# Three x tiles side by side with a fourth tile bank, and decay, beta and root with tokens on the partitions

**Profiler page.** The page is one execution under the profiler, slowest core; times in us unless marked ns, Lnnn a source line. Parts: engine busy times, 40 slices in busy tenths (PEclk is TensorE's granted clock), DMA queues, the critical chain, the costliest instruction groups (busy, mean ns, idle before and its releaser), DMA issues.

```text
span 1024.3 us, 13749 instructions; the slowest of 8 cores (1014.2 to 1024.3 us)
## 1 busy us (share of the span) xinstructions
PE 856.0 (84%) x5674; PEld 462.0 (45%) x5674; DVE 393.7 (38%) x772; ACT 228.1 (22%) x349; POOL 25.9 (3%) x56
## 2 busy tenths in 40 slices
PE   6998999999989999999999998666666666666675
PEld 4676867765656666666745433111112111111122
DVE  5798576755755677676663201000000000000001
ACT  5641221212212453344233201111111100000000
POOL 3000000000000000000000000000000000000000
PEclk9999999999999999999999999999999999999999
DMA  8973377767667875756999999999999999999995
GB/s 252 275 226 104 93 212 199 191 209 198 164 182 200 232 211 169 212 164 204 298 335 336 311 317 336 341 337 338 331 339 336 332 343 339 335 338 330 335 341 187
DMA packets 65535, 269.73 MB, mean 263 GB/s; under 512 B 8632, under 2 KB 22968, under 8 KB 43840
## 3 DMA queue, kind: packets, MB, share of 16 engines
q1 hardware_dynamic: 64160, 264.64, 82.2%
q0 software_dynamic: 1312, 4.21, 1.0%
HBM read 264.09 MB, written 4.73 MB: 262 GB/s over the span
## 4 chain that ended last, share of the span: by engine, by line
PE 45%; DMA 43%; DVE 9%; issue 2%; ACT 1%; SPq 1%; DVEq 0%; ACTq 0%
PE ps L835 19%; DMA w_raw<-w_stream_in 15%; DMA w_more<-w_stream_in 14%; PE ps L859 12%; DMA w_early<-w_stream_in 6%; DMA w_late<-w_stream_in 6%; PE ps L876 5%; PE ps L881 4%; DVE y_t L1325 2%; DMA vs<-kv_scratch 2%; DVE w_lo L1316 1%; PE ps L867 1%; DVE act L1672 1%; DVE rstd L1685 1%; PE ps L1019 1%
## 5 line engine op out<-in xcount | busy, mean ns | idle before, releaser
L835 PE MATMUL ps<-act,w_hi 128*128 128x512 f32 x768 | 256.7, 416 | 16.2 <-DVE act L1672 9.2
L835 PEld LDWEIGHTS ps<-act,w_hi 128*128 128x128 f32 x768 | 142.0, 193 | 57.8 <-issue 18.5
L1652 DVE TENSOR_TENSOR x<-x,ps 128x256 f32<-128x256 f32 x8 | 3.4, 422 | 415.3 <-PE ps L876 415.3
L835 PE MATMUL ps<-act,w_lo 128*128 128x512 f32 x384 | 153.9, 401 | 0.0
L859 PE MATMUL ps<-w_more,gate 128*64 128x512 f32 x248 | 61.6, 605 | 32.0 <-DMA w_more<-w_stream_in 32.0
L859 PE MATMUL ps<-w_raw,own_f 128*64 128x512 f32 x352 | 85.4, 600 | 0.0
L835 PEld LDWEIGHTS ps<-act,w_lo 128*128 128x128 f32 x384 | 73.8, 192 | 16.9
L859 PE MATMUL ps<-w_more,u_f 128*64 128x512 f32 x216 | 52.5, 605 | 28.6 <-DMA w_more<-w_stream_in 28.5
L859 PE MATMUL ps<-w_raw,u_f 128*64 128x512 f32 x208 | 50.7, 604 | 30.2 <-DMA w_raw<-w_stream_in 30.2
L1316 DVE TENSOR_TENSOR w_lo<-w_raw,w_hi 128x1024 fp32r<-128x1024 f32 x45 | 55.0, 1223 | 38.0 <-ACT w_hi L1072 37.7
L859 PE MATMUL ps<-w_raw,gate 128*64 128x512 f32 x184 | 45.7, 604 | 21.4 <-DMA w_raw<-w_stream_in 21.4
(11 more groups left out here) (280 smaller groups left out, 991.6 us busy)
## 6 DMA issues: line engine op xcount, KB each, us to landing
w_more<-w_stream_in SPq DMA_DIRECT2D x75, 1024.0 KB, 9.3
w_raw<-w_stream_in SPq DMA_DIRECT2D x129, 512.0 KB, 7.5
w_raw<-w_stream_in SPq DMA_DIRECT2D x64, 1024.0 KB, 9.3
w_late<-w_stream_in SPq DMA_DIRECT2D x18, 1024.0 KB, 9.4
w_early<-w_stream_in SPq DMA_DIRECT2D x18, 512.0 KB, 6.0
w_early<-w_stream_in SPq DMA_DIRECT2D x9, 1024.0 KB, 9.5
kv_scratch<-s_t POOLq DMA_DIRECT2D x16, 256.0 KB, 6.4
x_raw<-x_t_in SPq DMA_DIRECT2D x3, 1024.0 KB, 13.5
```

Of the source, the lines that this page charges most:

```text
L835: mm = nc.tensor.matmul(ps[:, bank, :], wt[:, SPLIT_INDEX[n] % SPLIT, w], a[:, k, :], start=first and kk == 0 and i == 0, stop=last and kk ...
```

**Old kernel.**

| what | before |
| --- | --- |
| median of 3 runs | 1017.2 us (1015.82 to 1065.77) |
| the profiled execution, its own time | 1026.07 us |
| its span, slowest core | 1024.3 us (cores 1014.2 to 1024.3) |
| TensorE matmul busy | 856.0 us, 84% |
| VectorE busy | 393.7 us, 38% |
| ScalarE busy | 228.1 us, 22% |
| bytes moved by the DMA engines | 269.73 MB, mean 263 GB/s |
| chain that ended last | TensorE 45%, DMA 43%, VectorE 9% |

**Computes.**

```python
def hybrid_layer(x, ...):
    h = rms_norm(x, attn_norm)                       # x: (1, 512, 2048) f32
    qkv, z, a, b, xb, yb, gate_gdn, gate_lru = jnp.split(h @ w_in, offsets, axis=-1)
    # gated_deltanet_branch: causal conv + SiLU on q, k, v, L2-normalised q and k, then
    g = -jnp.exp(a_log) * jax.nn.softplus(a + dt_bias)
    beta = jax.nn.sigmoid(b)
    o_gdn = gated_delta_rule_chunked(q, k, v, g, beta)   # uses cumsum of g in each chunk
    o_gdn = rms_norm(o_gdn, norm_gain) * jax.nn.silu(z)
    # rglru_branch: causal conv, two block gates, associative scan over the positions
    o_lru = h_scan * jax.nn.gelu(yb)
    merged = sigmoid(gate_gdn) * (o_gdn @ w_branch_gdn) + sigmoid(gate_lru) * (o_lru @ w_branch_lru)
    x = x + merged @ w_out
    x = x + jnp.square(jax.nn.relu(rms_norm(x, mlp_norm) @ w_up)) @ w_down
    return rms_norm(x, final_norm)
```

**Patch.** The last three x tiles go through the channel blocks side by side (two before), half of g1 moves behind them, bank 3 is a fourth tile bank and the norm results share bank 7. The first l tile waits for the recurrence head by head. The root mean square is computed with tokens on the partitions (4 columns), its reciprocal is spread back over all partitions by four matmuls with the identity, and decay and beta are computed as 128 x (4 x 8) arrays; the running sum within a chunk becomes a matmul with the causal mask.

```diff
-TILE_BANKS = (0, 1, 6)
+TILE_BANKS = (0, 1, 6, 3)
-NORM_BANKS = (7, 3)
+NORM_BANKS = (7,)
...
-    ("x4 x5", "-g7 g0"),
-    ("x6 x7", "g1-"),
-    ("", "-g1 g2 g3 l0 l1 l2 l3"),
+    ("x4", "-g7"),
+    ("x5 x6 x7", "g0"),
+    ("", "g1 g2 g3 l0 l1 l2 l3"),
...
+ROWS_AFTER = 1
-LAST = (("x", 6), ("x", 7))
+LAST = (("x", 5), ("x", 6), ("x", 7))
...
-            put("norm", 0, end, (0, 6.0))
+            roots = put("norm", 0, end, (0, 6.0))
+            plan[roots[0] + ROWS_AFTER].append(("norm", 0, 2))
         if (kind, index) == ("k", 3):
-            for stage, offset in ((0, 0.5), (1, 2.0), (2, 4.0), (3, 6.0), (4, 8.0), (7, 13.0), (8, 18.0), (5, 22.0), (6, 26.0)):
+            for stage, offset in ((0, 0.5), (1, 2.0), (2, 4.0), (3, 6.0), (4, 8.0), (6, 13.0), (5, 15.0)):
...
 # TensorE
-                    if kind == "l":
-                        pe.wait_ge(lru_ready, HEADS)
+                if kind == "l" and index == 0:
+                    pe.wait_ge(lru_ready, k0 + 1)
...
-                        nc.tensor.matmul(ps[:, norm_bank("norm", 0), :], ones[:, :], sq_sum[:, :], start=True, stop=True)\
-                            .then_inc(x_ss_done, 1)
+                        for c in range(CHUNKS):
+                            mm_ss = nc.tensor.matmul(ps[:, norm_bank("norm", 0), c:c + 1], sq_sum[:, c * P:(c + 1) * P], ones[:, 0:1],
+                                                     start=True, stop=True)
+                        mm_ss.then_inc(x_ss_done, 1)
...
-                    for n in range(2):
-                        for c in range(CHUNKS):
-                            mm = nc.tensor.matmul(ps[:, norm_bank("decay", 6), (n * CHUNKS + c) * 16:(n * CHUNKS + c + 1) * 16],
-                                                  ab[:, 7 + n, c * P:(c + 1) * P], ident[0:16, 0:16],
-                                                  start=True, stop=True)
-                    mm.then_inc(ab_t, 1)
+                    nc.tensor.matmul(ps[:, norm_bank("decay", 6), 0:CHUNKS * HEADS], causal[:, :],
+                                     g_tok[:, :, :].rearrange("p h c -> p (h c)"), start=True, stop=True)
+                    nc.tensor.matmul(ps[0:CHUNKS * HEADS, norm_bank("decay", 6), P:2 * P], g_tok[:, :, :].rearrange("p h c -> p (h c)"),
+                                     causal[:, :], start=True, stop=True).then_inc(ab_t, 1)
+
+            def r_rows():
+                pe.wait_ge(const_ready, 2)
+                pe.wait_ge(r_tok_ready, 1)
+                for c in range(CHUNKS):
+                    mm = nc.tensor.matmul(ps[:, norm_bank("norm", 0), c * P:(c + 1) * P], r_tok[:, c:c + 1].to_broadcast([P, P]),
+                                          ident[:, :], start=True, stop=True)
+                mm.then_inc(r_rows_done, 1)
...
 # ScalarE
+                if s == 0 and r == 0:
+                    act.wait_ge(ab_parts_done, 1)
+                    act.wait_ge(own_ready, 1)
+                    run(ab_parts[:, :], ps[:, B_R, :], ACT.Copy).then_inc(ab_parts_ready, 1)
+                if s == 2:
+                    act.wait_ge(r_rows_done, 1)
+                    run(rstd[:, :], ps[:, norm_bank("norm", 0), :], ACT.Copy).then_inc(rstd_ready, 1)
...
 # VectorE
-                        nc.vector.reciprocal(rstd[:, :], rstd[:, :]).then_inc(rstd_ready, 1)
...
-                        tt(ab_parts[:, :], ps[:, B_R, :], rstd[:, :], ALU.mult).then_inc(ab_parts_ready, 1)
+                        nc.vector.reciprocal(r_tok[:, :], r_tok[:, :]).then_inc(r_tok_ready, 1)
...
-                    log1p_reciprocal(ab[:, 3, :], ab[:, 4, :], ab[:, 2, :])
-                if s == 7:
-                    log1p_sum(ab[:, 5, :], ab[:, 4, :], ab[:, 2, :])
...
-                if s == 8:
-                    for c in range(CHUNKS):
-                        cols = slice(c * P, (c + 1) * P)
-                        chain.then(nc.vector.tensor_tensor_scan(ab[:, 7, cols], ones[0:2 * HEADS, :], ab[:, 5, cols], 0.0,
-                                                                ALU.mult, ALU.add))
-                    ts(ab[:, 8, :], ab[:, 6, :], 0.5, 0.5, ALU.mult, ALU.add).then_inc(ab_dve, 1)
+                    log1p_reciprocal(soft[:, 2, :, :], soft[:, 3, :, :], soft[:, 1, :, :])
+                    log1p_sum(soft[:, 4, :, :], soft[:, 3, :, :], soft[:, 1, :, :])
```

More of the change, by code:

```diff
@@ L400, in build_program @@
         sq_sum = rstd
+        r_tok = sb("r_tok", [P, CHUNKS])
         r_own = sb("r_own", [P, 2, TO])
@@ L435, in build_program @@
                 with ExitStack() as early:
-                    ab = sb("ab", [2 * HEADS, 9, T], where=early)
-                    ab_par = sb("ab_par", [2 * HEADS, 4], where=early)
                     ab_parts = sb("ab_parts", [P, T], where=early)
+                    ab = sb("ab", [P, CHUNKS, 2 * HEADS], where=early)
+                    soft = sb("soft", [P, 5, CHUNKS, HEADS], where=early)
+                    g_tok = sb("g_tok", [P, HEADS, CHUNKS], where=early)
+                    g_rows = sb("g_rows", [HEADS * CHUNKS, P], where=early)
+                    ab_par = sb("ab_par", [P, 4, HEADS], where=early)
                 with ExitStack() as units:
@@ L477, in build_program @@
         root_ready, rstd_ready, r_own_ready = sem("root_ready"), sem("rstd_ready"), sem("r_own_ready")
+        r_tok_ready, r_rows_done = sem("r_tok_ready"), sem("r_rows_done")
         r_col_done, r_col_ready = sem("r_col_done"), sem("r_col_ready")
@@ L481, in build_program @@
         ab_act, ab_dve, ab_t, ab_tok = sem("ab_act"), sem("ab_dve"), sem("ab_t"), sem("ab_tok")
+        g_tok_ready, g_rows_ready = sem("g_tok_ready"), sem("g_rows_ready")
         g_stored = sem("g_stored")
@@ L488, in build_program @@
         kv_stored = [sem(f"kv_stored{k}") for k in range(S_RING)]
-        norm_free = [sem(f"norm_free{n}") for n in range(2)]
+        norm_free = [sem(f"norm_free{n}") for n in range(len(NORM_BANKS))]
         yq_ready, tq_ready, sqq_ready = sem("yq_ready"), sem("tq_ready"), sem("sqq_ready")
@@ L551, in norm_bank @@
         def norm_bank(*key):
-            return NORM_BANKS[NORM_USE[key] % 2]
+            return NORM_BANKS[NORM_USE[key] % len(NORM_BANKS)]
         def norm_done(engine, *key):
-            engine.sem_inc(norm_free[NORM_USE[key] % 2], 1)
+            engine.sem_inc(norm_free[NORM_USE[key] % len(NORM_BANKS)], 1)
         def done_wait(engine, n):
@@ L717, in _ @@
                         sp.wait_ge(ab_done, 1)
-                        sp.dma_start(ab_par[:, 0:2], ab_par_in).then_inc(ab_par_loaded, 16)
+                        sp.dma_start(ab_par[:, 0:2, :], ab_par_in.partition_broadcast(P)).then_inc(ab_par_loaded, 16)
                     elif job == "invert" and stage == 4 and index + 1 < UNITS:
@@ L784, in _ @@
                     if job == "decay" and stage == 5:
-                        pool.wait_ge(ab_dve, 4)
-                        pool.dma_start(g_dram, ab[0:HEADS, 7, :]).then_inc(g_stored, 16)
+                        pool.wait_ge(g_rows_ready, 1)
+                        pool.dma_start(g_dram.rearrange("h (c t) -> (h c) t", t=P), g_rows[:, :]).then_inc(g_stored, 16)
                     elif job == "conv" and stage == 6:
@@ L799, in norm_wait @@
                 use = NORM_USE[key]
-                if use >= 2:
-                    pe.wait_ge(norm_free[use % 2], use // 2)
+                if use >= len(NORM_BANKS):
+                    pe.wait_ge(norm_free[use % len(NORM_BANKS)], use // len(NORM_BANKS))
             def begin(n, j):
@@ L970, in decay_step @@
                     norm_wait("decay", 0)
-                    nc.tensor.matmul(ps[0:2 * HEADS, norm_bank("decay", 0), :], fold_ab[:, :], ab_parts[:, :],
-                                     start=True, stop=True).then_inc(ab_done, 1)
+                    for c in range(CHUNKS):
+                        mm = nc.tensor.matmul(ps[:, norm_bank("decay", 0), c * 16:(c + 1) * 16], ab_parts[:, c * P:(c + 1) * P],
+                                              fold_ab[:, :], start=True, stop=True)
+                    mm.then_inc(ab_done, 1)
                 elif s == 6:
-                    pe.wait_ge(ab_dve, 4)
+                    pe.wait_ge(masks_ready, 1)
+                    pe.wait_ge(g_tok_ready, 1)
                     norm_wait("decay", 6)
-                    for n in range(2):
-                        for c in range(CHUNKS):
-                            mm = nc.tensor.matmul(ps[:, norm_bank("decay", 6), (n * CHUNKS + c) * 16:(n * CHUNKS + c + 1) * 16],
-                                                  ab[:, 7 + n, c * P:(c + 1) * P], ident[0:16, 0:16],
-                                                  start=True, stop=True)
-                    mm.then_inc(ab_t, 1)
+                    nc.tensor.matmul(ps[:, norm_bank("decay", 6), 0:CHUNKS * HEADS], causal[:, :],
[5 more added lines that the diff above has]
+                pe.wait_ge(r_tok_ready, 1)
+                for c in range(CHUNKS):
```

(70 more changed lines are left out.)

**Effect.** New time over old: 0.9951, so close to no change.

| what | before | after |
| --- | --- | --- |
| median of the runs compared | 1017.25 us (8 runs) | 1012.44 us (8 runs, 1010.69 to 1014.31) |
| ratio of after to before | | 0.9951, 95% interval 0.9934 to 0.9968 |
| span of the profiled execution, slowest core | 1024.3 us | 1012.2 us (cores 1002.6 to 1012.2) |

The kernel became 4.8 us faster, half a per cent.

What follows compares the result with a forecast made beforehand. TensorE was taken to bound the kernel until about 490 us, then the DMA engines at about 340 GB/s. The terms summed as 6 - 1 + 2 - 1 = 6 us off 1017.2 us: 1011 us, range 1001 to 1020.

Steps and rivals of the forecast that it cites:

- First term: Decay and root, 80 to 100 us: tokens on partitions cut waits, transposes and clock dip; 6 us gained, minus 1 us.
- Second term: Order around the last x tiles: 4 us gained, 6 us lost to later slots, about 4 us back; net 2 us.
- Third term: One norm bank for two: each x tile's second gate matmul waits for ScalarE, 1 to 2 us lost.

**Why the prediction was right in its time and where its terms were off.**

**The main cause.** The kernel is faster because VectorE no longer runs long instructions over 512 elements in each partition, in the decay (16 partitions) and in the root (128), while TensorE waits for VectorE to split the next weights. TensorE waited three times for the low part of a weight from 50 to 130 us in the kernel before, 5.4 us in all; with the token layout alone it waits for none there. With the token layout alone, tiles and banks ordered as before, the kernel took 1009.41 us against 1016.68, ratio 0.9934. Operations of the old sizes added back into the decay of that kernel, with results that nothing uses, took nearly all of it away: ratio 0.9986. That run isn't a pure return of the old wait, though: 3.2 us of its waits are at the decay's own matmul, which has its result later, and 1.4 us at the low weights. In the trace the stretch from 80 to 100 us shows it directly: TensorE busy for 16.65 us of 20 before and 20.0 us after, its clock 0.83 in the second half before (that is, part of the stretch at 1.2 GHz after a stretch with pauses) and 1.00 after.

**The chain from there to the end.** It was foreseen that TensorE bounds the first half and the DMA engines, at about 340 GB/s, the second, so that time won before 490 us moves the whole full-rate stage. For the token layout this held: its last wide matmul starts on average 6.5 us earlier than with the banks alone changed, and it gained 6.7 us. For the order it did not: with order and banks alone the last wide matmul came on average 12.6 us earlier than before and the kernel was 2.6 us slower, since the transfers did not go on in step. With half of g1 moved behind the x tiles and nothing else, 3.5 MB less had landed by 500 us, and the kernel took 9.7 us more than with the banks alone.

The Trainium skill, "DMA: Bandwidth & Descriptors", section Specifications, gives about 358 GB/s as the limit of HBM for one core. The trace stays some 4 to 6% below it: 335 to 343 GB/s from 600 to 900 us at full share, over the kernels here.

**First term, decay and root: mechanism right, size too small.** The prediction counted 6 us gained less 1 us for the matmuls that spread the root, 5 us; measured alone it is 0.66%, 6.7 us. Two parts were missed. The root's own reciprocal, 3353 ns long in the trace of before, holds back a weight split too, and TensorE was busy for only 22.9 us of 25 from 50 to 75 us; it is 25.0 us now. And only 2 us were counted for the clock, where 0.93 over 50 us (75 to 125 us) is 3.5 us on the slowest core. One part was counted too high: 1.4 us for the small transposes less 1 us for the spreading. TensorE's small matmuls for root and decay are busy 4.1 us in all before (2.0 us of it the transposes) and 3.9 us after, 0.2 us saved, so the gain isn't TensorE's own work. Waits of 5.4 us, clock of 3.5 us and 0.2 us make 9.1 us, more than the 6.7 us measured; where the rest went wasn't settled. Nor is it settled how the gain divides: with the old sizes added back into the decay 0.14% was left, but that run added waits of its own, so this is no price for the root alone.

**Second term, the order: sign wrong, and this is the step that failed.** The prediction counted 4 us for an earlier end of the x tiles, minus 6 us for four pieces that are consumed later, plus 4 us for slots that open earlier: 2 us gained. Order and banks alone measured 1.0026, 2.6 us lost. Moving half of g1 behind the x tiles and nothing else cost 1.09%, 11 us, where the terms make 2 us. The 4 us for the earlier end were not too many as a time on TensorE: the last wide matmul starts 6.5 us earlier on average than with the banks alone (502.7 against 509.2 us). (The eight matmuls were taken at 0.25 us each, which is the share of one record; the trace has two for each, so they are 4 us, not 2.) But nothing of it reached the end, because the transfers fell behind by more than the 2.1 MB of the four pieces: 3.5 MB by 500 us, nearly all of it in the last 25 us, at a DMA share of 0.40 against 0.87. There the queue stood 12.0 us on each of the eight cores, against 0.9 to 1.7 us with the banks alone, before the load of a block of k and v that waits for the delta rule, with the weights behind it. The prediction priced the slots and had no term for this wait; that the wait, and not the slots, made the whole 10 us was read from the traces and not tested by a run. The rest of the new order gives back 1.0109 to 1.0026, about 8 us, twice the 4 us counted; its parts (three tiles side by side, the l tile's wait) weren't run apart. Putting half of g1 back into the changed order did not bring 10 us, but nothing (0.997 against 0.9951 for the whole change), so these two parts can't be summed as if each stood alone. Where exactly the last 2.6 us of the order lie was not settled by a run, but the traces point at the stretch just behind the last wide matmul. From 500 to 525 us, on the slowest core of each, with order and banks alone and with the banks alone:

```profile
500.00:525.00 25.00, 22.91 (x190) 10.90 (x190) 17.34 (x33) 15.27 (x21) 0.96 (x1) 1.00 0.89 289
500.00:525.00 25.00, 22.03 (x153) 14.15 (x152) 13.43 (x36) 6.11 (x11) 1.01 (x1) 1.00 1.00 322
```

The 33 GB/s are 0.8 MB in this window, which take 2.4 us at 340 GB/s. With the new order the queue stands 10.7 to 10.9 us at one ring slot there, on all eight cores (the longest such wait with the banks alone is 4.6 to 5.7 us). But only four of them, the slower ones, drop to 275 to 289 GB/s, so this wait isn't the whole of it.

**Third term, one norm bank: right to within the noise.** 1 to 2 us lost were counted; the banks alone measured 1.0006 (0.9994 to 1.0018), 0.6 us that can't be told from none. The waits of the gate matmuls are 1.6 us on the slowest core, but only two of the eight second gate matmuls wait.

**The sum.** 5 + 2 - 1 = 6 us were forecast and 4.8 us measured. The sum is right because errors cancel: 1.7 us too little for the token layout (6.7 against 5), and 3.6 us too much for order and banks together (1 us gained was forecast, 2.6 us lost were measured). That the total came within 1.2 us is in this part luck.

The Trainium skill, "VectorE: DVE Perf Modes", section "Why `tensor_reduce` can't reduce along partition axis", says that each of the 128 lanes is a pipeline of its own and that the engine streams along the free dimension. By that rule an operation on 16 partitions costs what it costs on 128, and the trace agrees: 3342 ns for the reciprocal of 16x512 and 3353 ns for that of 128x512. The Trainium skill, "VectorE: DVE Perf Modes", section "The TRN2 errata", gives (N + 151) / 0.96 ns for an add of two f32 tensors with N elements in each partition; an estimate from it is 691 ns for 512 elements and 191 ns for 32, and the traces show 680 and 192 ns for operations on two f32 tensors of these sizes.

**What to carry to other kernels.**

Arithmetic on VectorE costs by the elements in each partition (3342 ns for the reciprocal of 16x512, 3353 ns for 128x512, 353 ns for 128x32): turn it until the partitions are full, even if a matmul is needed to bring the result back, and do so first where that engine also feeds TensorE. Where a ring of weights sets the pace of the second half, judge an order by the bytes that have landed, and not by when the compute-heavy tiles end: here an end 6.5 us earlier went with a kernel 9.7 us slower. Count them behind the last pause of the transfers. And look at what the queue itself waits for, since a load of another kind in the same queue can hold up the weights behind it, here for 12 us. Last, time each half of a two-part change by itself: here one half was a gain of 0.66% and the other a loss of 0.26%.

**What the runs showed of the hardware.**

The cores of the profiled execution after the change fall into two groups: four with spans of 1002.6 to 1003.7 us and four with 1008.3 to 1012.2 us. Windows from 265 to 290 us, core 3 (span 1003.6 us) and core 2 (span 1012.2 us):

```profile
265.00:290.00 25.00, 25.00 (x198) 17.87 (x197) 18.33 (x45) 6.25 (x11) 1.58 (x2) 1.00 0.72 219
```

```profile
265.00:290.00 25.00, 22.05 (x175) 15.82 (x171) 16.36 (x42) 5.23 (x9) 1.58 (x2) 0.93 0.83 237
```

```profile
PE ps L891 <- DMA vs<-kv_scratch: 2.9, 1, 2.9
```

The last line is core 2's wait from 250 to 320 us: TensorE waits 2.9 us for a block of k and v from memory, and its granted clock over the 25 us is 0.93. The other three of the longer group (cores 0, 5 and 6) show the same wait, 1.8 to 3.8 us, at clocks of 0.88 to 0.93; on cores 1, 3, 4 and 7 it is 0.2 us or none, at 1.00. The longer group also starts its first matmul on the low weights at 10.9 to 11.8 us, the shorter at 8.6 to 9.0 us. On core 2 TensorE stands from 282.3 to 285.2 us; from 286 to 288 us its clock is 0.50, the lower of its two levels (1.2 GHz), at 290 us it is 1.00 again. Over the 25 us that is 1.75 us of clock for a wait of 2.9 us on this core, and 3.0 us for 3.8 us on core 0. Since the metric is the slowest core, such a wait counts when it falls on that core. That it makes the two groups was read from this trace and not tested by a run, and other traces are against it being all: with order and banks alone, core 6 belongs to the longer group (1014.4 us) and has no such wait. The late start alone doesn't make them either: with the banks alone changed, the core that starts its low weights last (11.8 us) has the shortest span (1007.7 us).

The cost of a reciprocal on VectorE, 3342 ns for 512 elements in each lane, 353 ns for 32 and 203 ns for 8, is some 6.2 ns for each further element, (3342 - 353) / 480. An f32 add or multiply costs (680 - 192) / 480 = 1.0 ns.
